# Converting the output projection's and feed-forward weights in small pieces inside the sample's block of a fused encoder layer

### Which function is being tuned?

```python
m = silu(c) @ w_ada + b_ada                      # c (1024), w_ada (1024, 6144): sh1 sc1 g1 sh2 sc2 g2
h = rmsnorm(x, norm1_g) * (1 + sc1) + sh1
u, v, c_q, c_kv, k_r = split(h @ w_in)           # w_in (1024, 1696)
y_a = gelu(u) * (w_s-mix of gelu(v) + b_s)
q = norm(rmsnorm(c_q) @ w_uq);  k, vv = split(rmsnorm(c_kv) @ w_ukv)    # sample: cached latents in front
y_b = softmax(q k^T, block causal) vv
x = x + g1 * (concat(y_a, y_b) @ w_out)          # w_out (1024, 1024)
h2 = rmsnorm(x, norm2_g) * (1 + sc2) + sh2
gate, up = split(h2 @ w_ffn_in)                  # (1024, 5632)
x = x + g2 * ((silu(gate) * up) @ w_ffn_out)     # (2816, 1024)
```

### Which lines change?

- The conditioning vectors, norm1_g, norm2_g and q_norm_g are loaded as rows of 128 contiguous elements (five loads on a semaphore of their own), and TensorE transposes them in one instruction. The first tile of w_ada is issued behind these five loads and ahead of the constants; x_s is loaded with the constants.
- Only w_uq, w_in and w_ukv are still converted ahead of the sample's block. Their 13 steps are interleaved with the loads of w_ada, one after each tile of it, through buffers in KH and CH.
- The other weights go through `late_plan`: 8 pieces of w_out (512 KB), 48 of w_ffn_in (512 KB; 256 KB for every sixth), 22 of w_ffn_out (512 KB), so 78 pieces, with four load buffers in the upper half of FR and eight store buffers of 256 KB in AT. SP issues in order: wait for conversion i, its stores, load of piece i+4.
- DVE converts w_out's pieces between its cache instructions of the first group. ScalarE converts w_ffn_in's: 4 pieces in the first group, then 14 in each of the others and the last 2 behind them. DVE converts one piece of w_ffn_out in each of the first 22 units of the sample's attention.
- The cache's 16 tiles are loaded by two DMAs to VH, behind the gate matmuls, as VH holds the modulation until then. The gates are kept in XO, YB and HF in place of WC.
- The copy of w_ffn_in is laid out so that one load of the ring reads 8 KB in a row from each partition's line.
- w_s is transposed after w_ada's matmuls and no more before them.

```diff
@@ -156,6 +156,8 @@
             out.append((h * B.G + 1, "k", h + 1))
             if h in (0, 2, 4, 7):
                 out.append((h * B.G + 2, "v", h // 2 + 1))
+    if B.s:
+        out += [(i, "late", N_OUT + N_FI + i) for i in range(N_FO)]
...
 
-    kinds = [("in", k) for k in range(8)] + [("uq", k) for k in range(3)] + [("ukv", k) for k in range(2)] \
-        + [("out", k) for k in range(8)] + [("fo", k) for k in range(NJ // 2)] + [("fi", k) for k in range(8)]
-    eng = {"in": "act", "uq": "dve", "ukv": "act", "out": "dve", "fo": "dve", "fi": "act"}
-    nst = {"in": 4, "uq": 1, "ukv": 1, "out": 2, "fo": 4, "fi": 1}
+    kinds = [("uq", k) for k in range(3)] + [("in", k) for k in range(8)] + [("ukv", k) for k in range(2)]
+    eng = {"in": "act", "uq": "dve", "ukv": "act"}
...
+def late_plan():
+
+
+    kinds = [("out", k) for k in range(8)] + [("fi", (kc, j4)) for kc in range(8) for j4 in range(6)] + [("fo", j) for j in range(NJ)]
+    out, done, o = [], {"act": 0, "dve": 0}, 0
+    for kind, k in kinds:
+        eng = "act" if kind == "fi" else "dve"
+        done[eng] += 1
+        out.append((kind, k, eng, done[eng], o))
+        o += 1 if kind == "fi" else 2
+    return out, o
 
...
-    s_ffn_in = dram("s_ffn_in", [NJ * 128, 2048], "Internal", BF16)
+    s_ffn_in = dram("s_ffn_in", [NJ // 2 * 128, 4096], "Internal", BF16)
...
-    STG = [T(FR.h.bitcast(F32), 8192), ATf]
...
+    def gate(which, v, off, n):
+
+        if which:
+            return HFf(0, 128, v * 1024 + off, (1, n))
+        return YBf(0, 128, off, (1, n)) if v else XO(0, 128, 1024 + off, (1, n))
+
+    def late_in(i):
+
+        return 4096 + (i % 4) * 1024, S["ltl%d" % (i % 4)], 16 * (i // 4 + 1)
+
+    def late_out(o):
+
+        return (o % 8) * 1024, S["lts%d" % (o % 8)], 16 * (o // 8)
 
...
+        c = S["ldv"]
+        for b in range(2):
+            ld(SG(19 + 8 * b, 8, 0, (1, 128)), c2.d(b * D, (128, 8), (1, 128)), c)
+        ld(SG(0, 8, 0, (1, 128)), n1g.d(0, (128, 8), (1, 128)), c)
+        ld(SG(8, 8, 0, (1, 128)), n2g.d(0, (128, 8), (1, 128)), c)
+        ld(SG(16, 3, 0, (1, 128)), qng.d(0, (128, 3), (1, 128)), c)
+
+        def ada_load(i):
+            half, kc = i // 8, i % 8
+            q.wait_ge(S["p_ada"], i - 2)
+            t_, o_ = ada_stage(i)
+            ld(t_(0, 128, o_, (1, 3072)), w_ada.d(kc * 128 * 6144 + half * 3072, (6144, 128), (1, 3072)), ADA_S[i % 3])
+
+        def prep_load(i):
+            _, kind, k, _, _, _, _ = PREP[i]
+            if i >= 2:
+                q.wait_ge(S["prcA" if PREP[i - 2][3] == "act" else "prcV"], PREP[i - 2][4])
+            sem, fo = S["prl%d" % (i % 2)], (i % 2) * 1696
...
+        def prep_store(i):
+            _, kind, k, eng, done, _, _ = PREP[i]
+            sem, bo = S["prs%d" % (i % 2)], 6144 + (i % 2) * 1696
+            q.wait_ge(S["prcA" if eng == "act" else "prcV"], done)
...
+        ada_load(0)
         c = S["ldc"]
...
-                ld(s_ffn_in.d(k * 256, (2048, 128), (128 * 2048, NJ), (1, 256)), CHb(0, 128, bo, (256, NJ), (1, 256)), sem)
+            if i:
+                ada_load(i)
+            if i < len(PREP):
+                prep_load(i)
+            if 1 <= i <= len(PREP):
+                prep_store(i - 1)
         q.wait_ge(S["prs0"], PREP_ST[0])
         q.wait_ge(S["prs1"], PREP_ST[1])
+        q.wait_ge(S["p_ada"], 16)
+        q.wait_ge(S["v_ada"], 12)
+
+        def late_load(i):
+            kind, k, _, _, _ = LATE[i]
+            if i >= 4:
+                q.wait_ge(S["ltcA" if LATE[i - 4][2] == "act" else "ltcV"], LATE[i - 4][3])
+            fo, sem, _ = late_in(i)
+            if kind == "out":
+                ld(FRf(0, 128, fo, (1, 1024)), w_out.d(k * 128 * 1024, (1024, 128), (1, 1024)), sem)
+            elif kind == "fo":
+                ld(FRf(0, 128, fo, (1, 1024)), w_fo.d(k * 128 * 1024, (1024, 128), (1, 1024)), sem)
+            else:
+                kc, j4 = k
+                w = 128 * min(4, NJ - 4 * j4)
+                ld(FRf(0, 128, fo, (512, 2), (1, w)), w_fi.d(kc * 128 * 5632 + j4 * 512, (5632, 128), (DFF, 2), (1, w)), sem)
+
+        def late_step(i):
+
+            kind, k, eng, done, o = LATE[i]
+            q.wait_ge(S["ltcA" if eng == "act" else "ltcV"], done)
+            if kind == "fi":
+                (kc, j4), (bo, sem, _) = k, late_out(o)
+                n2 = min(4, NJ - 4 * j4) // 2
+                ld(s_ffn_in.d(2 * j4 * 128 * 4096 + kc * 512, (4096, 128), (128 * 4096, n2), (1, 512)), AT(0, 128, bo, (512, n2), (1, 512)), sem)
+            else:
+                for v in range(2):
+                    bo, sem, _ = late_out(o + v)
+                    if kind == "out":
+                        ld(s_wout[v].d(k * 1024, (8192, 128), (1, 1024)), AT(0, 128, bo, (1, 1024)), sem)
+                    else:
+                        ld(s_ffn_out[v].d(k * 512, (NJ * 512, 128), (128 * NJ * 512, 2), (1, 512)), AT(0, 128, bo, (512, 2), (1, 512)), sem)
+            if i + 4 < len(LATE):
+                late_load(i + 4)
+
+        def late_stored(n_out):
+
+            for k in range(8):
+                q.wait_ge(S["lts%d" % k], 16 * ((n_out + 7 - k) // 8))
 
...
-                        ld(CH(0, 128, l * LANE + 768, (1, 32)), ckr.d(kt * 128 * 32, (32, 128), (1, 32)), S["ldl%d" % l])
+                for i in range(4):
+                    late_load(i)
+                q.wait_ge(S["p_mod"], 1)
+                q.wait_ge(S["p_gbc"], 8)
+                ld(VHf(0, 128, 0, (288, 16), (1, 256)), cckv.d(0, (256, 128), (128 * 256, 16), (1, 256)), S["ld_c"])
+                ld(VHf(0, 128, 256, (288, 16), (1, 32)), ckr.d(0, (32, 128), (128 * 32, 16), (1, 32)), S["ld_c"])
+                for i in range(N_OUT + N_FI):
+                    late_step(i)
+                late_stored(2 * N_OUT)
             else:
                 for k in range(2, NJ // 2):
                     ring_gu(n - 1, k)
...
+                if kind == "late":
+                    late_step(a)
+                    continue
...
+            if B.s:
+                late_stored(N_LATE)
...
-                        q.wait_ge(S["ldl%d" % l], 32 * (g + 1))
+                        q.wait_ge(S["ld_c"], 32)
...
-                        e.tensor_copy(out=CHb(0, 128, 2 * o + 1600, (1, 256)), in_=CH(0, 128, o + 512, (1, 256))).then_inc(S["lg_cb"], 1)
+                        e.tensor_copy(out=CHb(0, 128, 2 * o + 1600, (1, 256)), in_=VHf(0, 128, i * 288, (1, 256))).then_inc(S["lg_cb"], 1)
...
         q = Q(e)
-        q.wait_ge(S["v_ws"], 1)
         q.wait_ge(S["g_const"], 9)
-        for g in range(4):
-            ins = e.transpose(out=PSb[7](0, 128, g * 128, (1, 128)), in_=QT(0, 128, 1024 + g * 128, (1, 128)), identity=id_(128))
-        ins.then_inc(S["p_ws"], 1)
+        q.wait_ge(S["ldv"], 80)
+        e.transpose(out=PS[7](0, 128, 256, (1, 35)), in_=SG(0, 35, 0, (1, 128)), identity=IDF(0, 35, 0, (1, 35))).then_inc(S["p_vt"], 1)
...
+        n_fi = [0]
+
+        def late_fi(count):
+
+            while n_fi[0] < count:
+                i = N_OUT + n_fi[0]
+                n_fi[0] += 1
+                _, (kc, j4), _, _, o = LATE[i]
+                (fo, ld_sem, ld_v), (bo, st_sem, st_v) = late_in(i), late_out(o)
+                n2 = min(4, NJ - 4 * j4) // 2
+                q.wait_ge(ld_sem, ld_v)
+                q.wait_ge(st_sem, st_v)
+                e.activation(out=AT(0, 128, bo, (256, 2), (512, n2), (1, 256)), in_=FRf(0, 128, fo, (512, 2), (256, n2), (1, 256)),
+                             func=AF.Copy).then_inc(S["ltcA"], 1)
 
...
+                        if g:
+                            late_fi(4 + 14 * (g - 1) + 2 * (l + 1))
...
                         e.activation(out=KB(0, 96, l * 128, (512, 8), (1, 128)), in_=PSb[b](0, 96, 0, (128, 8), (1, 128)), func=AF.Copy).then_inc(FREE[b], 1)
+                        late_fi(l + 1 if g == 0 else 4 + 14 * (g - 1) + 8 + 3 * (l + 1) // 2)
...
+                late_fi(N_FI)
                 load_keys(e, q, 0, 0)
...
+        def late_gate(i):
+
+            kind, k, _, _, o = LATE[i]
+            fo, sem, val = late_in(i)
+            q.wait_ge(sem, val)
+            for v in range(2):
+                bo, st_sem, st_v = late_out(o + v)
+                q.wait_ge(st_sem, st_v)
+                ins = e.tensor_tensor(out=AT(0, 128, bo, (1, 1024)), in0=FRf(0, 128, fo, (1, 1024)), in1=gate(int(kind == "fo"), v, 0, 1024),
+                                      op=ALU.mult)
+            ins.then_inc(S["ltcV"], 1)
...
+                        if g == 0:
+                            late_gate(l)
...
+                if B.s and u < N_FO:
+                    late_gate(N_OUT + N_FI + u)
...
```

More of the change, by code:

```diff
@@ new lines, in prep_load @@
+        def prep_load(i):
[3 more added lines that the diff above has]
+            sem, fo = S["prl%d" % (i % 2)], (i % 2) * 1696
+            if kind == "in":
+                ld(KHf(0, 128, fo, (1, 1696)), w_in.d(k * 128 * 1696, (1696, 128), (1, 1696)), sem)
+            elif kind == "uq":
```

(53 more changed lines are left out.)

133 lines of the change are left out of this document (45 added, 88 removed).

### What did one profiled run look like?

One profiled execution on the slowest core, in us unless ns is written; L12 is line 12 of the kernel. 1 busy time (PEld: TensorE's weight loads), 2 busy tenths in 40 slices (PEclk: granted clock), 3 DMA queues, 4 the chain that ended last, 5 costly groups with the idle time before them and its releaser, 6 DMA issues.

```text
span 2797.7 us, 37061 instructions; the slowest of 8 cores (2775.9 to 2797.7 us)
## 1 busy us (share of the span) xinstructions
PE 2144.0 (77%) x10991; PEld 1006.2 (36%) x10991; DVE 893.6 (32%) x1181; ACT 1125.7 (40%) x2069; POOL 481.9 (17%) x1013
## 2 busy tenths in 40 slices
PE   5900003456699789879988999899989998999999
PEld 1200002244244335334433444344444443444444
DVE  0115302223633534343334333332333323322221
ACT  0020133332333323443364248425852586249720
POOL 0000003404224005101400320032003200230000
PEclk9855556667899889999999999999999999999999
DMA  6578995464744853665486367636763665356445
GB/s 191 203 220 258 286 301 172 125 224 134 268 144 152 246 192 128 198 197 183 143 251 211 113 194 218 199 110 194 211 211 106 206 196 192 135 166 189 133 154 158
DMA packets 210634, 525.44 MB, mean 188 GB/s; under 512 B 57797, under 2 KB 111621, under 8 KB 202886
## 3 DMA queue, kind: packets, MB, share of 16 engines
q1 hardware_dynamic: 182154, 489.43, 55.1%
q10 hardware_dynamic: 28288, 33.64, 3.6%
HBM read 434.85 MB, written 88.15 MB: 187 GB/s over the span
## 4 chain that ended last, share of the span: by engine, by line
PE 63%; DMA 12%; DVE 6%; POOL 5%; issue 5%; SPq 4%; ACT 4%; ACTq 1%; DVEq 0%; POOLq 0%
PE ps L1019 19%; PE ps L1034 10%; PE ps L1182 8%; PE ps L1210 7%; PE ps L1227 5%; POOL ST L824 4%; DMA AT<-w_ffn_in 3%; PE ps L949 3%; DMA KH<-s_k_p 2%; PE ps L1058 2%; DVE CH L1668 2%; PE ps L1164 2%; DMA AT<-w_ffn_out 2%; SPq L534 2%; SPq L588 2%
## 5 line engine op out<-in xcount | busy, mean ns | idle before, releaser
L1416 ACT ACTIVATE CH<-ps 128x512 bf16<-128x512 f32 (+3 forms) x1176 | 632.2, 559 | 270.9 <-PE ps L1182 234.3
L1019 PE MATMUL ps<-HF,FR 128*128 128x512 bf16 (+1 forms) x3168 | 664.4, 367 | 18.6 <-DVE UT L1566 8.1
L1034 PE MATMUL ps<-FR,AT 128*128 128x512 bf16 (+1 forms) x1452 | 486.9, 394 | 24.0 <-DVE HA L1523 16.9
L1019 PEld LDWEIGHTS ps<-HF,FR 128*128 128x128 bf16 x3168 | 293.1, 101 | 350.2 <-issue 46.8
L1182 PE MATMUL ps<-QT,KH 96*128 96x512 bf16 (+1 forms) x1024 | 358.0, 375 | 63.7 <-DMA KH<-s_k_p 38.8
L1210 PE MATMUL ps<-CH,VH 128*128 128x512 bf16 (+1 forms) x1024 | 355.6, 368 | 13.8 <-ACT CH L1416 13.8
L1668 DVE RECIPROCAL CH<-ps 64x512 f32<-64x512 f32 (+1 forms) x72 | 219.2, 3044 | 406.5 <-PE ps L1210 405.8
L1299 ACT ACTIVATE SG<-ps 128x512 f32<-128x512 f32 (+1 forms) x198 | 110.0, 556 | 448.0 <-PE ps L1019 440.7
L1534 DVE TENSOR_TENSOR AT<-ps,SG 128x512 bf16<-128x512 f32 (+1 forms) x198 | 126.5, 639 | 386.2 <-PE ps L1019 374.6
L824 POOL TENSOR_TENSOR ST<-ST,CF 128x1 f32<-128x1 f32 (+5 forms) x181 | 244.9, 1353 | 27.2 <-POOL ST L821 0.5
L976 PE MATMUL ps<-CB,VG 64*128 64x64 bf16 x8 | 0.9, 225 | 304.2 <-DVE VG L1513 303.4
(11 more groups left out here) (153 smaller groups left out, 2122.0 us busy)
## 6 DMA issues: line engine op xcount, KB each, us to landing
FR<-s_ffn_in SPq DMA_DIRECT2D x99, 1024.0 KB, 5.7
FR<-s_ffn_out SPq DMA_DIRECT2D x64, 768.0 KB, 6.8
FR<-s_ffn_out SPq DMA_DIRECT2D x64, 640.0 KB, 5.0
CH<-x_p SPq DMA_DIRECT2D x48, 512.0 KB, 6.3
WC<-s_wout SPq DMA_DIRECT2D x9, 2048.0 KB, 8.1
FR<-w_ada SPq DMA_DIRECT2D x11, 1536.0 KB, 8.5
XO<-y_p SPq DMA_DIRECT2D x56, 256.0 KB, 5.6
y_p<-XO SPq DMA_DIRECT2D x56, 256.0 KB, 5.5
```

The costliest lines, as they stand in the source:

```text
L1019: ins = e.matmul(PS[b](0, 128, 0, (1, B.NQ)), lhsT=FR(0, 128, base + (j % 2) * 2048 + kc * 256 + part * 128, (1, 128)), rhs=HF(0, 128, kc ...
L1034: ins = e.matmul(PS[b](0, B.rows, 0, (1, 512)), lhsT=AT(0, 128, j * TB + tts[i] * B.rows, (1, B.rows)), rhs=FR(0, 128, base + (j - OCH[c][ ...
L1416: e.activation(out=CHb(0, rk, B_PT + ((B.u0 + u) % 4) * 512 + c0, (1, ncol)), in_=PS[b](0, rk, c0, (1, ncol)), func=AF.Exp, scale=SCALE).t ...
```

### How fast was the old version?

| | us |
|---|---|
| three runs: median (lowest to highest) | 2794.9 (2792.15 to 2804.29) |
| profiled execution: its own time | 2799.24 |
| profiled execution: span of its slowest core, from first to last instruction | 2797.7 |
| spans of the eight cores | 2775.9 to 2797.7 |
| PE busy / ScalarE busy / DVE busy / GpSimd busy | 2144.0 / 1125.7 / 893.6 / 481.9 |
| mean DMA rate over the span | 188 GB/s, 525.44 MB |

### What was predicted before the run?

The prediction took the preparation to be bound by transfers, movable into the sample's cache stage and attention. 2799.2 - 273 + 87 + 66 + 3 = 2682, forecast as 2678 us since the profiled execution stood 4.3 above the median; range 2632 to 2740.

### Faster or slower?

New time over old: 0.9675, so faster.

| | before | after |
|---|---|---|
| median of four runs each (lowest to highest after) | 2794.11 | 2700.82 (2694.21 to 2725.01) |
| ratio, with its 95% interval | | 0.9675 [0.9611, 0.9739] |
| profiled execution, its own time | 2799.24 | 2699.85 |
| its span, slowest core | 2797.7 (core 7) | 2698.3 (core 3) |
| mean DMA rate over the span | 188 GB/s | 195 GB/s |

The kernel is 3.3% faster: 93 us of the 117 that the sum gave. Some executions of a kernel run at a lower granted clock on one half of the chip; every ratio here leaves those out.

What follows compares the result with a forecast made beforehand.

Steps and rivals of the forecast that it cites:

- A DMA share above 0.9: Sign of being right: this share from the first cast of the cache to the attention's end, at 270 to 290 GB/s.
- TensorE waited longer than 10 us for a head's keys: Sign of being wrong: such waits by TensorE for the key loads of the sample's attention.
- Term 1: Start of the block: earlier loads and less preparation let the cache stage start at 183 instead of 456, minus 273 us.
- (a): During w_ada TensorE's clock falls and stays at half, matmuls end at 180 instead of 145, 2713 us; chance 0.10.
- Term 2: Cache stage: 48.3 MB of transfers at 280 GB/s take 172 us, before 85, plus 87 us.
- Term 3: The sample's own projections: no piece falls due there, 0 us.
- Term 4 and 5: Attention: 31.5 MB at 280 GB/s, plus 66 us; behind its last unit, stores and block 1's weights share DMA, plus 3.
- Blocks 1 to 8: After the sample's block: the same work, with wider rows of the ring's loads under matmuls, 0 us.
- (b): Cache stage and attention: pieces overlap no better than two buffers, 243 GB/s, 45 us more, 2723 us; chance 0.18.
- (c): Cache stage and attention: pieces overlap better, 323 GB/s, 37 us less, first part 9 us shorter, 2632 us; chance 0.08.
- (d): Cache stage and attention: pieces run one by one, about 7 us each, 2940 us; decided from 5.1 us; chance 0.04.
- (e): Ahead of the block: preparation is not relieved, as conversions still precede the block's work, 2724 us; chance 0.02.

Runs made afterwards that it cites:

- e1_spread: Changed kernel with b_ada's loads cut in 16 parts each; ratio 0.9662 to the kernel before the change.
- e10_later: Changed kernel with eight buffers, earlier keys, spread b_ada, and constants, b_ada and x_s loaded behind w_ada's third tile; ratio 0.9573 to the kernel before.
- e8_dbl: Changed kernel with each converted piece of w_ffn_in stored twice, 11.5 MB more; ratio 0.9721 to the kernel before.
- e3_two: Changed kernel with two load buffers for the late pieces in place of four; ratio 0.9840 to the kernel before.
- e4_eight: Changed kernel with eight load buffers for the late pieces in place of four; ratio 0.9582 to the kernel before.
- e9_mid: Changed kernel with eight buffers, earlier keys, spread b_ada, and six w_ffn_out pieces moved to the own projections; ratio 0.9573 to the kernel before.
- e2_keys: Changed kernel with the next head's keys issued one unit earlier; ratio 0.9606 to the kernel before.
- r_after: The changed kernel itself run a second time, nothing altered; ratio 0.9628 to the kernel before.

### Why was the prediction right, and where its terms missed?

The time lies inside the range, 23 us above the number, and the forecast mechanism is the one that happened: the transfers of w_out and the feed-forward now stand in the cache stage and the attention, and that costs less than it saves. Not every step held. A DMA share above 0.9, one of the prediction's signs of being right, came in neither stage (0.88 and 0.73). One of its signs of being wrong did come: TensorE waited longer than 10 us for a head's keys. Terms 1, 2 and 4 below say why. 17.6 of the 23 us are in the sum; the other 5 are that the profiled execution of after stood 1.0 below its median, while that of before was taken as 4.3 above.

**Term 1, minus 273: mis-sized, minus 259.1.** The first matmul (11.3 us against 10) was right. So were the 21.9 us from the last matmul of w_ada to ScalarE's square of x_s (forecast 23, to the end of the gates) and the 14.2 us from there to the first cast (14.7). The last matmul ended at 160.4 and not at 145. The step that failed is "14 more small loads end at about 10.6 us ... at a share of 0.93": it costed them by SP's issue time and gave them no time in the queue. From 10.6 to 33 us the DMA engines moved 110 GB/s. At the 312 of the next window the same 22.4 us would have moved 4.5 MB more, 14 us of transfers, which is about all that is missing. After it the share was 0.96 to 0.98 until 150 us, above the forecast.

The trace shows which of the small loads the queue was in. The DMA view of core 3 from 17 to 24 us:

```profile
DMA packets 417, 0.02 MB, mean 3 GB/s; under 512 B 417, under 2 KB 417, under 8 KB 417
```

Of these 417 packets 369 have 64 bytes, and the others 4. Only the four loads of the halves of qr_g and kr_g have rows of 64 bytes (16 float32 elements to each of 128 partitions, 512 rows in all). About 50 of these packets move in a us. The rows of w_s (512 bytes) follow from 24 us on. On core 7 of e1_spread 382 packets of 64 bytes move in the same 7 us, so spreading b_ada couldn't remove that. In e10_later, on core 0, 497 of them move between 30 and 40 us, the place of its new hole. No run leaves these four loads out, so what that would give is not shown. The clock explains little: a tile took 5.3 to 7.9 us, as rival (a) had it in its milder form, and TensorE was idle ahead of all but two of the later tiles, for a load.

**Term 2, plus 87: plus 93.7.** Right in kind. Volume: 178 us at 269 GB/s are 47.9 MB, forecast 48.3. Rate: 269 against 280. e8_dbl shows that added bytes cost their full time; e3_two and e4_eight show that the share is limited by what is in flight up to four. What the sum took as cover (DVE 42.5 us busy, ScalarE 76.4, in 178) held in total, but not at each moment. Windows inside the stage, core 3:

```profile
198.00:204.00 6.00, 5.92 (x20) 2.53 (x21) 4.26 (x9) 2.79 (x5) 3.45 (x6) 0.50 0.01 3
204.00:243.00 39.00, 12.67 (x61) 6.39 (x59) 21.03 (x26) 10.35 (x13) 19.81 (x15) 0.59 0.99 312
243.00:253.00 10.00, 0.00 (x0) 0.00 (x0) 1.57 (x3) 5.90 (x9) 3.80 (x4) 0.50 0.50 121
253.00:290.00 37.00, 10.25 (x56) 5.76 (x56) 4.95 (x11) 14.82 (x17) 8.47 (x14) 0.59 0.99 302
290.00:295.00 5.00, 0.00 (x0) 0.00 (x0) 0.69 (x1) 4.34 (x7) 0.27 (x2) 0.50 0.23 57
330.00:340.00 10.00, 0.00 (x0) 0.00 (x0) 1.68 (x3) 5.90 (x9) 4.04 (x5) 0.50 0.45 105
```

Between four holes, 31 us together, the rate is 302 to 312 GB/s at a share of 0.97 and more; nearly all that the mean share of 0.88 lacks lies in the holes. The first is SP's wait for DVE's first gate product. The other three stand between groups of tiles, and ScalarE's timeline shows why:

```profile
234.71 7.11 ACTq L567 DMA_DIRECT2D s_v_s<-VB  x4
241.97 0.60 ACT L1409 ACTIVATE CH<-ps 128x512 f32<-128x512 f32 x1 [7.07 <-issue]
246.96 0.60 ACT L1413 ACTIVATE VB<-ps 128x512 bf16<-128x512 f32 x1 [4.39 <-DMA s_v_s<-VB]
247.45 1.56 ACT L1347 ACTIVATE AT<-FR 128x1024 bf16<-128x1024 f32 x2
```

ScalarE issues the group's four value stores, 7.11 us, then waits 4.39 us for them to land before it may overwrite VB. In this time it converts no piece, SP (which waits for a conversion) issues nothing from 236.5 to 248.6, and the DMA engines run out of work. "While it waits for a piece, the copies behind it wait too" was forecast; here the pieces wait behind ScalarE's stores. No run changed that order.

**Term 3, 0.** Between the last store of the cache and the first scores there were 21 us in both kernels. e9_mid shows why "no piece falls due there" is no free gain: pieces put there cost about what they save later.

**Term 4 and 5, plus 69: plus 72.2, right in size and partly wrong in its reason.** "A key load has 15 us ... It fits" failed. The load took 5.8 us in the chain and began only behind DVE's product, two stores and a piece's load. TensorE waited up to 17.8 us for it; the DMA share was 0.73 where more than 0.9 was forecast. It didn't show in the size because the volume was over-estimated too: about 118 us (134.5 less the 16 that stood behind the attention before) at 241 GB/s are 28.5 MB, not 31.5. At 280 GB/s these would take 102 us. Of these 16 us, e2_keys gives back 10 to 11.

**Blocks 1 to 8, 0: minus 6.2** on the slowest core, but plus 4.0 by the medians of the cores (2164.5 and 2168.5) and minus 1.1 in r_after. None that can be told from nothing.

**The rivals.** (a) A granted clock of 0.5 through w_ada didn't come: the windows show 0.87 and 0.89 once the tiles flow, a mean between the two levels of 1.2 and 2.4 GHz, and from 60 to 110 us 0.83. The Trainium skill, "TensorE: Matmul & The Clock Gate", section "Loop structure matters more than you think", warns of a DMA wait between bursts; the trace agrees in part, 7.45 us for a tile behind 16.78 us of idleness, 7.91 behind 4.61 and 5.31 behind 1.24. (b) 243 GB/s came true in the attention (241) and not in the cache stage (269). That four pieces do no better than two fell in e3_two: two give 214 there. The reason given for it, in-order waits and pieces that fall due unevenly, is what the holes of term 2 show. (c) Better overlap did not come over a whole stage, where the means are 269 and 241; between the holes of the cache stage there were 302 to 312. (d) One by one, 7 us a piece: by the prediction's own count the two stages took 178 + 116 = 294 us for 78 pieces, 3.8 us each, where it expected 3.6 and put the limit at 5.1. (e) The preparation was relieved; its longest stretch, from the end of w_ada to the first cast, went from 335.1 to 36.3 us.

**Left open.** Why the 64-byte rows move so slowly, and why the hole differs between cores (the second tile's matmuls start at 26.8 to 36.1 us in one execution). What the four 64-byte loads, or another place for ScalarE's value stores, would be worth. What TensorE's 82 us of waiting for keys would shrink to, once they are issued earlier, if they didn't share the queue with the pieces.

### What carries over to other kernels?

Moving transfers under a stage hides only the part of them that the stage leaves free: here 223 us of them became 167, so count the bytes of both stages before counting idle engines. A latency-critical load that shares an in-order queue with a stream must be issued one step further ahead than it needed alone, because it now waits behind the stream's waits and its bytes. An engine that feeds such a stream must not stop for something else: ScalarE's stores between groups brought the DMA share down to 0.23 to 0.50 for 5 to 10 us each time. And cost small loads at the head of a kernel by the rate that the DMA engines show behind them, not by their issue times.

A kernel with the keys one unit earlier is probably the better version of this change: its all-core median span was 2678.8 and 2678.1 in two executions, against 2689.7 and 2683.4, and its ratio 0.9606 and 0.9592 (0.9675 and 0.9628 for the changed kernel; the second of each ran on one chip). More buffers on top of it (0.9566 and 0.9623) can't be told from it.
